# Several outputs in step with the chunks of a normed input, and the second weight block split ahead of the norm

### Which function is being tuned?

```python
h_lat = modulate(rms_norm(x_lat, g_mix[l]), sh1, sc1)
z = h @ p['w_in']
...
h_lat = modulate(rms_norm(x_lat, g_ffn[l]), sh2, sc2)
u = h @ p['w_up']
...
h = rms_norm_2(x, ln_mix_pre[layer])
z = h @ w_in
...
h = rms_norm_2(x, ln_ffn_pre[layer])
(jax.nn.silu(h @ w_gate) * (h @ w_up)) @ w_down
```

### What was edited?

A new helper runs several products side by side, one k after the other. The latents of the first model and the even layer use it for two products of block 0; the up-projections, the gated FFNs and the odd layer use it for four products of blocks 0 and 1. In these, and in the layers' output projections ahead of them, the split of the second block moves from after the norm to before the logarithm. The even layer's second block stays where it was.

```diff
+        def mm3_side(products, gates):
+            n = len(gates)
+            for k in range(n):
+                pe.wait_ge(*gates[k])
+                last = []
+                for dst, pairs in products:
+                    a, b = pairs[k]
+                    pe.e.matmul(dst, a[0], b[0], start=k == 0, stop=False)
+                    pe.e.matmul(dst, a[0], b[1], start=False, stop=False)
+                    last.append(pe.e.matmul(dst, a[1], b[0], start=False, stop=k == n - 1))
+            return last
...
 def act_out(l):
...
+            act_prepare()
             for i, s in enumerate(mine(l)):
                 act_log(("x1", l), s, DC, s[1] - s[0], i, D)
...
 def dve_out(l):
...
+            dve_prepare()
...
 def pe_ffn(l):
             for half in range(2):
+                first = range(2) if half == 0 else ()
+                ws_of = [pe_block("w_up", l, m) for m in first]
+                together = [(l, half, m, LAT, g) for m in first for g in range(2)]
+                if together:
+                    dst_of = [banks.take(pe, "up", *key, place=turn6.next()) for key in together]
+                    last = mm3_side([(ps, [(ws_of[m](k, g * P, (g + 1) * P), h_part(k, *LAT)) for k in range(DC)])
+                                     for ps, (_, _, m, _, g) in zip(dst_of, together)], h_gates(l, 1, LAT))
+                    for key, ins in zip(together, last):
+                        ins.then_inc(*product("up", *key))
...
 def act_ffn(l):
-                if s == LAT:
+                if s == LAT and i:
                     act_prepare()
...
 def pe_glu(l, site):
             for half in range(2):
+                first = range(2) if half == 0 else ()
+                if first:
+                    ws_of = [pe_block("ffn_up", l, m) for m in first]
+                    pe_side([(("glu", l, 0, m, g), ws_of[m], g * P) for m in first for g in range(2)], pre_gates(site))
+                    for m in first:
+                        pe_ends(("ffn_up", l, m), "glu", l, 0, m, 1)
...
 def act_glu(l):
             for i, (half, m) in enumerate(glu_steps()):
-                act_prepare()
+                if i:
+                    act_prepare()
...
 def dve_out_linear():
-            for _ in range(DC // 2):
+            for _ in range(DC // 2 + 1):
                 dve_prepare()
```

More of the change, by code:

```diff
@@ L871, in pe_latents @@
                     w = pe_block("w_in", l, blk)
+                    together = {}
+                    if blk == 0:
+                        keys = [(l, name, m, LAT) for m in range(mn)]
+                        dst_of = [banks.take(pe, "latent", *key, place=turn6.next()) for key in keys]
+                        last = mm3_side([(ps, [(w(k, m * P, (m + 1) * P), h_part(k, *LAT)) for k in range(DC)])
+                                         for m, ps in enumerate(dst_of)], h_gates(l, 0, LAT))
+                        for key, ins in zip(keys, last):
+                            ins.then_inc(*product("latent", *key))
+                            together[key[2]] = True
                     for m in range(mn):
                         for i, s in enumerate(latent_streams(l, name)):
-                            ps = banks.take(pe, "latent", l, name, m0 + m, s, place=turn6.next())
-                            mm3(ps[:, 0:s[1] - s[0]], [(w(k, m * P, (m + 1) * P), h_part(k, *s)) for k in range(DC)],
-                                h_gates(l, 0, s)).then_inc(*product("latent", l, name, m0 + m, s))
+                            if not (s == LAT and m0 + m in together):
+                                ps = banks.take(pe, "latent", l, name, m0 + m, s, place=turn6.next())
+                                mm3(ps[:, 0:s[1] - s[0]], [(w(k, m * P, (m + 1) * P), h_part(k, *s)) for k in range(DC)],
+                                    h_gates(l, 0, s)).then_inc(*product("latent", l, name, m0 + m, s))
                             if len(squares) >= len(latent_streams(l, name)):
@@ L1616, in pe_ffn @@
             for half in range(2):
+                first = range(2) if half == 0 else ()
[7 more added lines that the diff above has]
+                        ins.then_inc(*product("up", *key))
                 for m in range(HALF_FC):
-                    w = pe_block("w_up", l, half * HALF_FC + m)
+                    w = ws_of[m] if m in first else pe_block("w_up", l, half * HALF_FC + m)
                     for s in mine(l):
                         for g in range(2):
+                            if (l, half, m, s, g) in together:
+                                continue
                             ps = banks.take(pe, "up", l, half, m, s, g, place=turn6.next())
@@ L1816, in pe_project, with pe_side @@
             mm3(ps, [(w(k, col, col + P), x(k, *ALL)) for k in range(nk)], gates).then_inc(*product(*key))
+        def pe_side(products, gates):
+            dst_of = [banks.take(pe, *key, place=turn6.next()) for key, _, _ in products]
+            last = mm3_side([(ps, [(w(k, col, col + P), h_part(k, *ALL)) for k in range(DC)])
+                             for ps, (_, w, col) in zip(dst_of, products)], gates)
+            for (key, _, _), ins in zip(products, last):
+                ins.then_inc(*product(*key))
         def pe_tokens(key, w, width, gates):
@@ L1868, in pe_even @@
                 w = pe_block("ev_w_in", 0, b)
-                if b < 4:
+                if b == 0:
+                    pe_side([(("ev", j), w, j * P) for j in range(2)], pre_gates(site))
+                    pe_ends(("ev_w_in", 0, b), "ev", 1)
+                elif b < 4:
                     for j in range(2):
@@ L1987, in pe_glu @@
             for half in range(2):
+                first = range(2) if half == 0 else ()
[4 more added lines that the diff above has]
+                        pe_ends(("ffn_up", l, m), "glu", l, 0, m, 1)
                 for m in range(HALF_FC):
+                    if m in first:
+                        continue
                     w = pe_block("ffn_up", l, half * HALF_FC + m)
@@ L2027, in dve_glu @@
             for i, (half, m) in enumerate(glu_steps()):
-                dve_prepare()
+                if i:
+                    dve_prepare()
                 g = GLU[:, i % 2, :]
@@ L2189, in pe_odd_in @@
             block, waiting = None, []
+            first = [c for c in chunks if c[1] in (0, 1)]
+            if first:
+                ws_of = [pe_block("od_w_in", 0, b) for b in range(2)]
+                pe_side([(("od", what), ws_of[b], col) for what, b, col, _ in first], pre_gates(site))
+                for what, b, _, _ in first:
+                    pe_ends(("od_w_in", 0, b), "od", what)
+                waiting = [(what, view) for what, _, _, view in first if what in ROPED]
             for what, b, col, view in chunks:
+                if b in (0, 1):
+                    continue
                 if b != block:
@@ L2205, in act_odd_in @@
         def act_odd_in(chunks):
-            block = None
+            block = 0 if chunks is KEYS_IN else None
             for what, b, col, view in chunks:
@@ L2225, in dve_odd_in @@
         def dve_odd_in(chunks):
-            block, waiting = None, []
+            block, waiting = 0 if chunks is KEYS_IN else None, []
             for what, b, col, _ in chunks:
@@ L2230, in dve_odd_in @@
                     block = b
+                if b in (0, 1):
+                    waiting += [what] if what in ROPED else []
+                    continue
                 if what == "v":
```

### What did one profiled run look like?

One profiled execution on the slowest core, in us unless ns is written; L12 is line 12 of the kernel. 1 busy time (PEld: TensorE's weight loads), 2 busy tenths in 40 slices (PEclk: granted clock), 3 DMA queues, 4 the chain that ended last, 5 costly groups with the idle time before them and its releaser, 6 DMA issues.

```text
span 4005.7 us, 42507 instructions
## 1 busy us (share of the span) xinstructions
PE 3524.1 (88%) x17750; PEld 2926.5 (73%) x17750; DVE 1902.5 (47%) x2651; ACT 1433.3 (36%) x2176; POOL 335.5 (8%) x260
## 2 busy tenths in 40 slices
PE   7788779979999986787797999878999876979997
PEld 5667668868888875676586888666888665857886
DVE  5554655547735344445455644344333555334233
ACT  4443452224313334333423323333222344243222
POOL 0000001121101100000001101031000200220001
PEclk9999889989999998898898999989999867989999
DMA  5001004323322120010252332211222200212222
GB/s 191 32 19 56 22 21 155 130 86 110 120 72 73 57 79 31 6 56 20 77 204 106 122 107 89 94 63 67 89 104 100 71 6 0 85 53 80 94 94 69
DMA packets 67774, 311.46 MB, mean 78 GB/s; under 512 B 8320, under 2 KB 15232, under 8 KB 45568
## 3 DMA queue, kind: packets, MB, share of 16 engines
q1 hardware_dynamic: 67584, 308.76, 22.3%
HBM read 298.25 MB, written 10.49 MB: 77 GB/s over the span
## 4 chain that ended last, share of the span: by engine, by line
PE 68%; DVE 16%; ACT 9%; issue 3%; POOL 2%; DMA 2%; SPq 1%; POOLq 0%; ACTq 0%; DVEq 0%
PE psum L618 20%; PE psum L619 20%; PE psum L620 20%; DVE arena L1355 2%; DVE arena L1421 2%; DVE split_weights L589 2%; PE psum L1081 2%; ACT arena L1209 2%; DMA arena<-w_ada_dram 1%; POOL arena L1811 1%; DVE split_high L1369 1%; ACT split_weights L578 1%; DVE arena L813 1%; PE psum L1107 1%; ACT arena L2502 1%
## 5 line engine op out<-in xcount | busy, mean ns | idle before, releaser
L618 PE MATMUL psum<-split_inputs,split_weights 128*128 128x512 f32 (+1 forms) x3080 | 1156.3, 375 | 108.2 <-DVE split_inputs L1533 34.3
L619 PE MATMUL psum<-split_inputs,split_weights 128*128 128x512 f32 (+1 forms) x3080 | 1138.2, 370 | 0.0
L620 PE MATMUL psum<-split_inputs,split_weights 128*128 128x512 f32 (+1 forms) x3080 | 1136.5, 369 | 0.0
L618 PEld LDWEIGHTS psum<-split_inputs,split_weights 128*128 128x128 f32 x3080 | 590.7, 192 | 240.4 <-issue 97.3
L589 DVE TENSOR_TENSOR split_weights<-arena,split_weights 128x2048 fp32r<-128x2048 f32 (+3 forms) x246 | 509.8, 2073 | 512.3 <-ACT split_weights L578 511.9
L620 PEld LDWEIGHTS psum<-split_inputs,split_weights 128*128 128x128 f32 x3080 | 590.2, 192 | 97.0
L619 PEld LDWEIGHTS psum<-split_inputs,split_weights 128*128 128x128 f32 x3080 | 591.7, 192 | 94.0 <-issue 3.4
L578 ACT ACTIVATE split_weights<-arena 128x2048 fp32r<-128x2048 f32 (+3 forms) x246 | 413.7, 1683 | 175.5 <-PE psum L620 175.5
L618 PE MATMUL psum<-split_hidden,split_weights 128*128 128x512 f32 (+1 forms) x880 | 324.1, 368 | 0.3 <-DVE split_weights L589 0.2
L619 PE MATMUL psum<-split_hidden,split_weights 128*128 128x512 f32 (+1 forms) x880 | 323.9, 368 | 0.0
L620 PE MATMUL psum<-split_hidden,split_weights 128*128 128x512 f32 (+1 forms) x880 | 323.7, 368 | 0.0
(11 more groups left out here) (301 smaller groups left out, 4772.4 us busy)
## 6 DMA issues: line engine op xcount, KB each, us to landing
arena<-w_up_dram SPq DMA_DIRECT2D x44, 1024.0 KB, 4.8
arena<-ffn_up_dram SPq DMA_DIRECT2D x44, 1024.0 KB, 4.8
arena<-w_ada_dram SPq DMA_DIRECT2D x80, 512.0 KB, 3.8
arena<-w_in_dram SPq DMA_DIRECT2D x32, 1024.0 KB, 4.8
arena<-w_down_dram SPq DMA_DIRECT2D x32, 704.0 KB, 4.1
arena<-ffn_down_dram SPq DMA_DIRECT2D x32, 704.0 KB, 4.0
arena<-od_w_in_dram SPq DMA_DIRECT2D x13, 1024.0 KB, 4.7
arena<-w_ada_dram SPq DMA_DIRECT2D x8, 1024.0 KB, 12.9
```

The source lines that it names most:

```text
L618: pe.e.matmul(dst, a[0], b[0], start=i == 0, stop=False)
L619: pe.e.matmul(dst, a[0], b[1], start=False, stop=False)
L620: ins = pe.e.matmul(dst, a[1], b[0], start=False, stop=i == n - 1)
```

### How long did it take before?

| what | value |
|---|---|
| time of the profiled execution | 4007.45 us |
| its span | 4005.7 us |
| mean granted TensorE clock | 0.935 |
| TensorE busy | 3524.1 us (88%) |
| VectorE busy | 1902.5 us (47%) |
| ScalarE busy | 1433.3 us (36%) |
| GpSimd busy | 335.5 us (8%) |
| weight splits on ScalarE, L578 | 246, mean 1683 ns |
| weight splits on VectorE, L589 | 246, mean 2073 ns |

### What was predicted before the run?

TensorE bounds the kernel (88% busy), VectorE where a norm feeds a projection. Losses 7 + 6 + 2 + 5 + 4.5 less gains 4.7 and 1 make 18.8 us, taken as 15: 4022 us, range 4010 to 4033.

### Faster or slower?

Run time went up by 0.64%.

The changed kernel takes 4034.74 us (median of 4, 4031.77 to 4041.44). Against the runs of before on the same chips the ratio is 1.0064, with a 95% interval of 1.0051 to 1.0077: about 26 us slower. One run of before that took 6233.6 us is left out of it.

What follows compares the result with a forecast made beforehand.

Steps and rivals of the forecast that it cites:

- layer 0's up-projection: Block 2's wait for a weight slot there was put at net about 0, because context work lies behind it.
- Small waits to remove: Chunk waits at eight sites: about 5.1 us each for the first stays, the rest is under 0.5 us a chunk.
- The two slots: Blocks 0 and 1 end together, delaying block 2's split: net loss near 7 us in layer 1's up-projection, 3 per gated FFN, 2 odd layer.
- The slow rate after a stand: Standing 4 to 8 us brings TensorE's slow rate back: about 1.5 us at three sites, 4.5 in the sum.
- The later logarithm: The split ahead of the norm delays the logarithm 1.0 us at five sites, 5 in all; some was expected to hide.
- The gain in layer 0's latents: Two outputs in step in layer 0's latents were to gain about 4.7 us.
- The gain in the even layer: Two outputs in step in the even layer were to gain about 1 us.
- The strongest way to the other side: Block 2's split finds its slot early enough, so eight sites each keep 2 to 4 us: 3995 us; chance of faster 0.07.

Runs made afterwards that it cites:

- two in step and the late split: Against the kernel before: two outputs in step at all eight sites, second block still split after the norm; 3995.08 us, ratio 0.9958.

### Why the prediction had the direction right and the size too small

The main cause: split weight blocks live in two slots, and a slot is free only when the last product of its block has ended. With four outputs in step, of blocks 0 and 1, both slots come free together, and TensorE stands for block 2's weights at four sites (8.10, 4.28, 3.52 and 4.28 us) and for them and then a bank at the fifth (3.88 us). With two in step instead of four, and nothing else changed, the kernel takes 4002.33 us instead of 4034.74. With four in step but block 2 split ahead of the evictions, at four of the five sites, it takes 4024.64 us.

Two steps of the forecast failed. It put layer 0's up-projection at net about 0, and that stage cost 5.2 us; and it took 3.8 us off its own sum of 18.8 because some of the delays of the logarithm would hide, and none did. With the 3.8 us left in and 4.2 us more for layer 0's up-projection (5.2 less the 1 that it had for the logarithm) the sum is 23.0 us, against 26 measured; where the last 3 come from stays open.

- **Small waits to remove.** The prediction gave under 0.5 us a chunk, and the first chunk's wait, about 5.1 us at each of eight sites, as not recoverable. The small waits were that short: 28 of them, 11.5 us in all, of which 10.9 are gone. But the first wait in layer 0's latents was 10.4 us and not 5.1, so there was less to remove than 57.8 less eight times 5.1, and two first waits grew with the later logarithm, from 5.17 to 6.97 and from 5.14 to 6.11 us.
- **The two slots.** It forecast a stand of about 7.5 us in layer 1's up-projection and shorter ones in the gated FFNs and the odd layer. Measured were 8.10, 4.28, 4.28 and 3.52 us. Layer 1's FFN was forecast at about 9.5 us and cost 9.2; each gated FFN at 4.0 to 5.5, and cost 5.6 and 4.9. That the totals agree so well is partly luck. The slow rate after a stand was put at 1.5 us at three sites. TensorE ran at a granted clock of 0.50 to 0.54 after all five stands, for 2.7 to 6.1 us, which by the starts of its matmuls is an estimated 1.3, 2.9, 1.6, 1.5 and 1.5 us, 8.8 instead of 4.5. In layer 1 the stand of 8.10, these 2.9 and the 1.0 of the later logarithm make 12.0 us, so the products in step gave back about 2.8 there, where the forecast counted 0.5. The two errors offset each other.
- **Layer 0's up-projection was the largest miss.** Next to the net of about 0 it had 1 us for the logarithm, since products of the 256 context tokens lie between; it cost 5.2 us, and with two outputs in step instead of four 0.2. The traces show two things that the sum lacked. First, the norm starts 1.8 us later there, not 1.0: TensorE waited 6.97 us for the first chunk against 5.17 before. With two token groups the sum over partitions was ready before ScalarE had loaded its table, so the whole 1.9 us of the split was in the way. The timeline of ScalarE, two lines of the kernel before and then two of the changed one, has the logarithm right behind its table load before, with no wait between them:

```profile
888.42 1.28 ACT L663 ACT_TABLE_LOAD   x1
889.71 1.05 ACT L663 ACTIVATE arena<-psum,arena 128x512 f32<-128x512 f32 x2
...
888.40 1.89 ACT L578 ACTIVATE split_weights<-arena 128x2048 fp32r<-128x2048 f32 x1
...
891.61 1.05 ACT L676 ACTIVATE arena<-psum,arena 128x512 f32<-128x512 f32 x2
```

  Second, the four early products hold their banks until the elementwise steps come to them in the old order (block 0's two token groups, then block 1's). The timelines of ScalarE and VectorE of the changed kernel show it:

```profile
930.18 1.90 ACT L578 ACTIVATE split_weights<-arena 128x2048 fp32r<-128x2048 f32 x1
931.99 1.42 ACT L1686 ACTIVATE arena<-psum,arena 128x512 f32<-128x512 f32 x2
...
930.65 1.22 DVE L1444 CUSTOM_DVE_ANT_0 arena<-arena 128x1024 f32<-128x1024 f32 x1
...
933.07 2.28 DVE L589 TENSOR_TENSOR split_weights<-arena,split_weights 128x2048 fp32r<-128x2048 f32 x1
935.27 0.74 DVE L1718 SCALAR_TENSOR_TENSOR arena<-psum,arena 128x511 f32<-128x511 f32 x1
936.04 0.75 DVE L1721 SCALAR_TENSOR_TENSOR arena<-psum,arena 128x511 f32<-128x511 f32 x1
```

  Block 2's weights are split by 935.4, after two dot products of other work (L1444, the second not shown), and the bank of block 1's first product comes free at 936.8; TensorE, done at 933.0, starts at 936.94. Of the 3.88 us the bank is the last 1.5. No run changed the order of the evictions alone, so what that order costs is read from this trace and not shown by a run. The Trainium skill ("Perfetto Trace Analysis", section "Optimizing Tensor Performance", Matmuls) says to rotate independent products through PSUM banks so that evicting one overlaps the next. The kernel rotates through six, and here that was not enough: the bank whose turn it was held a product that was made early and evicted late, and TensorE waited for it.
- **The later logarithm.** Moving the split of the second weight block ahead of it was put at 5 us in all, of which "some will hide", so that 18.8 was cut to 15. Nothing hid. Measured from the last weight split ahead of the norm, TensorE's first matmul behind it came 1.80, 0.98, 1.02, 1.02 and 1.01 us later at the five sites, 5.8 us. With only this move added to the old kernel the time rose by 0.16% (0.07 to 0.26%), 5 us by the medians.
- **The gain in layer 0's latents.** 4.7 us was forecast, and 4.7 is what the trace shows there, but the agreement is chance: three other kernels with the same code up to layer 0's FFN show 6.1 to 6.4 us there, and the one with the old code for the latents shows 2.0. By the start of layer 0's FFN those three kept 3.1 to 4.2 us of it and the trace of the changed kernel nothing. That is a difference between executions of the same code, and may be part of the 7 us by which this execution lies above the median.
- **The gain in the even layer.** 1 forecast, 1.5 measured.
- **Open.** Layer 1 up to its output projection and the odd layer grew by 5.2 and 5.0 us. The first grew by 5.5 with two in step as well, by 3.9 with block 2 split first, by 2.1 with the early split alone and by 0.7 with two in step and the late split. It is spread over layer 1's attention, in code that the change doesn't touch; whether it is the changed phase or chance isn't settled. Of the odd layer's 5.0 us, 2.1 are there at its sixth weight split, at 3197 us in the trace of before (3 were forecast), and 2.9 come in the 209 us without a weight split that follow; why is open too.

The strongest way to the other side, that block 2's split finds its slot early enough (3995 us), didn't come about with four outputs. Its mechanism is that of the variant that leaves block 1 out of the group: two in step with the late split takes 3995.08 us. That the numbers agree is chance, as that variant gained 0.6 to 2.8 us at the FFNs and the odd layer, and 3.8 up to layer 0's FFN.

### What carries over to other kernels?

Computing more outputs in step pays only until the engine has no idle time left between two input chunks. Here an input chunk comes every 1.45 us and two outputs fill it with 1.36 us of matmuls (six starts 0.227 us apart); the third and fourth output only move work. Before grouping products, look at what frees the buffers: a group that takes every slot of a double buffer turns the preparation of the next block, and the whole chain of evictions queued ahead of it, into a wait. A preparation moved ahead of a norm is free only if its engine is idle there for its whole length: the 1.9 us split of weights cost 1.0 us where ScalarE had waited 0.83 us after its table load, and 1.8 us where it had not waited.

### What did the runs show of the hardware?

The slow rate after a stand need not begin with the restart. In the second gated FFN TensorE stood 4.28 us and restarted slowly; in the first it stood equally long, restarted at the full rate and fell to the slow one 0.9 us later, while it was working without a gap (granted clock 0.97 from 2785.7 to 2786.5, and 0.52 from there to 2790.0). Its timeline in the changed kernel, first the first gated FFN, then the second:

```profile
2785.76 0.50 PE L618 MATMUL psum<-split_inputs,split_weights 128*128 128x512 f32 x1 [4.28 <-DVE split_weights L589]
2786.09 0.39 PE L619 MATMUL psum<-split_inputs,split_weights 128*128 128x512 f32 x1
2786.32 0.51 PE L620 MATMUL psum<-split_inputs,split_weights 128*128 128x512 f32 x1
2786.63 0.63 PE L618 MATMUL psum<-split_inputs,split_weights 128*128 128x512 f32 x1
2787.06 0.63 PE L619 MATMUL psum<-split_inputs,split_weights 128*128 128x512 f32 x1
...
3674.06 0.80 PE L618 MATMUL psum<-split_inputs,split_weights 128*128 128x512 f32 x1 [4.28 <-DVE split_weights L589]
3674.65 0.63 PE L619 MATMUL psum<-split_inputs,split_weights 128*128 128x512 f32 x1
```

Starts go from 0.23 us apart (2786.09 to 2786.32) to 0.43 (2786.63 to 2787.06). So a short first matmul after a stand (0.50 us here, 0.80 in the second gated FFN) doesn't tell that the stand costs no clock. The windows view gives the granted clock (stretch; busy time of TensorE, its weight loads, VectorE, ScalarE, GpSimd; granted clock; DMA share and GB/s), for layer 1's up-projection of the changed kernel:

```profile
2185.00:2209.00 24.00, 23.68 (x96) 19.28 (x96) 10.38 (x16) 6.18 (x10) 0.00 (x0) 0.91 0.07 30
2209.00:2217.20 8.20, 0.12 (x1) 0.00 (x0) 4.96 (x6) 5.33 (x6) 1.26 (x1) 0.74 0.00 0
2217.20:2223.30 6.10, 6.08 (x14) 4.79 (x15) 3.92 (x6) 2.43 (x3) 1.27 (x1) 0.50 0.46 173
```

0.50 is 1.2 GHz, the lower of the two levels. For 6.1 us TensorE is busy throughout and makes 14 matmuls where the full rate (0.227 us from start to start) makes 27, so this stand costs an estimated 2.9 us more than its own length. The three stands of 2.97 us in the kernel that splits block 2 first differ among themselves. Its windows, after the stand in layer 1's up-projection and after that in the first gated FFN:

```profile
2207.20:2208.20 1.00, 0.95 (x4) 0.81 (x5) 0.96 (x2) 0.30 (x1) 0.00 (x0) 1.00 0.07 8
2208.20:2211.60 3.40, 3.40 (x10) 2.62 (x9) 1.85 (x3) 0.70 (x2) 1.27 (x1) 0.50 0.88 306
...
2778.00:2784.00 6.00, 6.00 (x28) 4.97 (x27) 1.75 (x5) 0.87 (x2) 0.00 (x0) 1.00 0.48 198
```

The first fell to 0.50 for 3.4 us, 1 us after its restart; the first gated FFN stayed at the full clock (the second fell too, to a mean of 0.71 from 3662.1 to 3668.0). A stand of 2.97 us thus cost either nothing more or about 1.6 us more (an estimate, from 3.4 us at half rate), and its length alone doesn't tell which. All four stands of 3.5 to 4.3 us in the changed kernel were followed by the slow rate. The Trainium skill ("TensorE: Matmul & The Clock Gate", section "Wait — 56ns, not 53.3ns?") gives starts 426.7 ns apart for 512 columns at the lower level, which agrees with the 0.43 us here, and 215.7 ns at the full one. Here it is 0.227 us at the full one (a mean over six starts of the changed kernel, 2779.73 to 2781.09), 11 ns more, and the measurement decides.
